# Four ada buffers instead of eight, x loaded first, and a reordered layer norm tail in a conformer trunk layer

### What does this kernel compute?

```python
cs = silu(c)
mod = cs @ ada_w + ada_b
sh1, sc1, g1, sh2, sc2, g2 = split(mod, 6)
h = rms_norm(x, norm1_g) * (1 + sc1) + sh1
a, gt = split(h @ w_in + b_in, 2)
u = a * sigmoid(gt)
u = depthwise_causal_conv(u, w_dw, 31 taps) + b_dw
u = silu(layer_norm(u, ln_g, ln_b))
x = x + g1 * (u @ w_out + b_out)
h = rms_norm(x, norm2_g) * (1 + sc2) + sh2
x = x + g2 * (square(relu(h @ w1)) @ w2)
return rms_norm(x, final_g)
```

### What does the change do?

The ada units of the first stage go through 4 buffers throughout (before: 8 for the first 16 units, two pairs of them in memory that later holds the high and low parts of h). The queue loads c and x first, then the ada units. On VectorE the sums of squares of x come ahead of the ada reductions, and in the loop over chunks the reductions are two units further back. On ScalarE the first four squares come between the pieces of silu(c). In the layer norm, the sum of chunk 14 comes ahead of the convolution taps that TensorE makes for chunk 15, its square earlier on ScalarE, and the filler matmuls between the sums and behind the first spread are gone.

```diff
-ADA0_DEEP = 16
+        late_squares = (pacc, sig)
...
             def load_ada0(a):
-                if a >= 8:
-                    sp.wait_ge(ada_used, a - 7 if a < ADA0_DEEP + 4 else a - ADA0_SLOTS + 1)
-                n = a % 8 if a < ADA0_DEEP else a % 4
-                sp.dma_start(slot0(a), ada[:, a, :]).then_inc(ada0_in[n], 16)
+                if a >= ADA0_SLOTS:
+                    sp.wait_ge(ada_used, a - ADA0_SLOTS + 1)
+                buf, n = adar if home(a) < 2 else raw, home(a)
+                sp.dma_start(buf[:, n:n + 1, :], ada[:, a:a + 1, :]).then_inc(ada0_in[n], 16)
...
-            sp.dma_start(quad[0:1, :], c.rearrange("(a n) -> a n", a=1)).then_inc(c_in, 16)
-            for a in range(4):
-                load_ada0(a)
+            sp.dma_start(csb[0:1, :], c.rearrange("(a n) -> a n", a=1)).then_inc(c_in, 16)
             for i in range(4):
                 load_x(i)
-            load_ada0(4)
-            load_ada0(5)
+            for a in range(3):
+                load_ada0(a)
             sp.dma_start(pr[:, 0:COL["w_dw"]], par[:, 0:COL["w_dw"]]).then_inc(par_in, 16)
             load_unit0(0)
-            load_ada0(6)
+            load_ada0(3)
+            load_ada0(4)
             load_unit0(1)
-            load_ada0(7)
+            for a in range(5, 8):
+                load_ada0(a)
             for q in range(2, A1):
                 for a in range(4 * q, 4 * q + 4):
                     load_ada0(a)
                 load_unit0(q)
...
             pe.wait_ge(s1_done, LATE + 1)
             token_sums(0, 0, s1, True)
+            pe.wait_ge(conv_done, KC - 1)
+            token_sums(0, 0, ch(xb, KC - 2), False)
             pe.wait_ge(glu_done, KC)
...
             token_sums(1, 0, s2, True)
-            keep_busy(2, 6, B0)
-            for c in range(LATE, KC):
-                pe.wait_ge(conv_done, c + 1)
-                last = token_sums(0, 0, ch(xb, c), False)
-                if c == KC - 1:
-                    last.then_inc(mean_in, 1)
-                else:
-                    keep_busy(2, 6, B0)
-                pe.wait_ge(csq_done, c + 1)
-                token_sums(1, 0, sig if c % 2 else sq, False).then_inc(ln_used, 1)
+            pe.wait_ge(csq_done, KC - 1)
+            token_sums(1, 0, late_squares[0], False)
+            pe.wait_ge(conv_done, KC)
+            token_sums(0, 0, ch(xb, KC - 1), False).then_inc(mean_in, 1)
+            pe.wait_ge(csq_done, KC)
+            token_sums(1, 0, late_squares[1], False).then_inc(ln_used, 1)
             pe.wait_ge(mean_done, 1)
             spread(4, 12)
-            keep_busy(2, 6, B0)
             pe.wait_ge(root_done, 2)
             spread(2, 8)
...
+            c_silu(0)
+            for k in range(4):
+                x_square(k)
+            for n in range(1, D // T):
+                c_silu(n)
             preload(ACT.Sqrt)
+            for k in range(4, KC):
+                x_square(k)
...
+            c_square(KC - 2)
             begin_sums(KC - 1)
             side_products(KC - 1)
-            c_square(KC - 2)
...
-            dve.wait_ge(cs_ready, D // T)
-            for a in range(4):
-                ada_reduce(a)
             for i in range(KC // 2):
                 one, two = x_squares[2 * i % 4], x_squares[2 * i % 4 + 1]
                 dve.wait_ge(xsq_done, 2 * i + 2)
                 dve.tensor_tensor(one[:], one[:], two[:], ALU.add).then_inc(pair_done, 1)
-            ada_reduce(4)
+            dve.wait_ge(cs_ready, D // T)
+            for a in range(3):
+                ada_reduce(a)
             inverse(1)
-            ada_reduce(5)
...
             scale_x(0)
+            ada_reduce(3)
             split_lo(0)
             for k in range(KC):
-                a = (6, ADA0, 8)[k] if k < 3 else 2 * k + 4
+                a = (4, ADA0, 6)[k] if k < 3 else 2 * k + 2
                 if a < ADA0:
                     ada_reduce(a)
```

More of the change, by code:

```diff
@@ L91, in trunk_kernel @@
         eps = sb("eps", [P, 1])
-        with ExitStack() as first:
-            sb("hhi_low", [P, KC * T // 2], scope=first)
-            ada_h = sb("ada_h", [P, 2, U], scope=first)
         hhi = sb("hhi", [P, KC * T], F32R)
         xb = sb("xb", [P, KC * T])
-        with ExitStack() as first:
-            sb("hlo_low", [P, KC * T // 2], scope=first)
-            ada_l = sb("ada_l", [P, 2, U], scope=first)
         hlo = sb("hlo", [P, KC * T], F32R)
@@ L148, in trunk_kernel @@
         g2_in = [sem(f"g2_in{i}") for i in range(2)]
-        ada0_in = [sem(f"ada0_in{i}") for i in range(8)]
+        ada0_in = [sem(f"ada0_in{i}") for i in range(ADA0_SLOTS)]
         out_done = sem("out_done")
@@ L233, in wait_raw @@
                 eng.wait_ge(raw_in[q % RAW], 16 * (n + 1) + (16 // RAW) * off)
-        def slot0(a):
-            n = a % 8 if a < ADA0_DEEP else a % 4
-            return (adar, raw, ada_h, ada_l)[n // 2][:, n if n < 4 else n % 2, :]
         def home(a):
@@ L244, in ada_slot @@
         def ada_slot(a):
-            if a < ADA_B:
-                return slot0(a)
             return adar[:, home(a), :] if home(a) < 2 else raw[:, home(a), :]
@@ L251, in wait_ada @@
             if a < ADA_B:
-                n = a // 8 if a < ADA0_DEEP else 2 + (a - ADA0_DEEP) // 4
-                eng.wait_ge(ada0_in[a % 8 if a < ADA0_DEEP else a % 4], 16 * (n + 1))
+                eng.wait_ge(ada0_in[home(a)], 16 * (a // 4 + 1))
             elif a < G2_LATE:
@@ L507, in _ @@
             for n in range(D // T):
-                pe.matmul(ps[:, n, :], ones[0:1, :].to_broadcast([1, P]), quad[0:1, n * T:(n + 1) * T], start=True,
+                pe.matmul(ps[:, n, :], ones[0:1, :].to_broadcast([1, P]), csb[0:1, n * T:(n + 1) * T], start=True,
                           stop=True, skip_group_check=True).then_inc(c_spread, 1)
@@ L687, in h_hi, with c_silu, x_square @@
                 act.activation(ch(hhi, k), src[:], ACT.Copy).then_inc(hhi_done, 1)
-            for n in range(D // T):
+            def c_silu(n):
                 act.wait_ge(c_spread, n + 1)
                 act.activation(csb[:, n * T:(n + 1) * T], ps[:, n, :], ACT.Silu).then_inc(cs_ready, 1)
-            preload(ACT.Sqrt)
-            act.wait_ge(c_spread, D // T)
-            for k in range(KC):
+            def x_square(k):
                 act.wait_ge(x_in[k // 4], 16)
@@ L698, in _ @@
                 act.activation(x_squares[k % 4][:], ch(xb, k), ACT.Square).then_inc(xsq_done, 1)
+            c_silu(0)
[3 more added lines that the diff above has]
+                c_silu(n)
+            preload(ACT.Sqrt)
+            for k in range(4, KC):
+                x_square(k)
             act.wait_ge(xsq_used, KC // 2)
@@ L740, in c_square @@
                 act.wait_ge(conv_done, c + 1)
-                late = c > LATE
-                if not late:
+                if c < LATE:
                     act.wait_ge(s2_done, c + 1)
-                act.activation((sig if late and c % 2 else sq)[:], ch(xb, c), ACT.Square).then_inc(csq_done, 1)
+                out = sq if c < LATE else late_squares[c - LATE]
+                act.activation(out[:], ch(xb, c), ACT.Square).then_inc(csq_done, 1)
             def tap(out, c, j, **kw):
@@ L1102, in _ @@
             chain(dve.scalar_tensor_tensor(st[:, 0:4], ps[:, 0, 0:4], 1.0 / D, st[:, 12:16], ALU.mult, ALU.mult))
-            dve.wait_ge(ln_used, KC - LATE)
+            dve.wait_ge(ln_used, 1)
             chain(dve.scalar_tensor_tensor(st[:, 0:4], ps[:, 1, 0:4], 1.0 / D, st[:, 0:4], ALU.mult, ALU.subtract))
```

### Where does the old version spend its time?

The page is one execution under the profiler, slowest core; times in us unless marked ns, Lnnn a source line. Parts: engine busy times, 40 slices in busy tenths (PEclk is TensorE's granted clock), DMA queues, the critical chain, the costliest instruction groups (busy, mean ns, idle before and its releaser), DMA issues.

```text
span 2019.3 us, 21629 instructions
## 1 busy us (share of the span) xinstructions
PE 1974.2 (98%) x8665; PEld 1617.7 (80%) x8665; DVE 1077.7 (53%) x1167; ACT 675.9 (33%) x749; POOL 260.4 (13%) x145
## 2 busy tenths in 40 slices
PE   6999999999999999999999999999999999999997
PEld 2778888878888888888888888888888888888886
DVE  6989999968899875233233323322322322333244
ACT  5455555453423422321231231132123213212333
POOL 0009999910000000000000000000000000000001
PEclk9999999999999999999999999999999999999999
DMA  9962222238797475222222222222222222222212
GB/s 395 369 263 105 104 83 104 104 125 343 297 414 268 178 298 219 103 86 102 95 93 103 88 99 104 97 90 104 89 98 100 88 103 91 96 104 86 101 63 84
DMA packets 46120, 299.71 MB, mean 148 GB/s; under 512 B 4737, under 2 KB 4993, under 8 KB 11137
## 3 DMA queue, kind: packets, MB, share of 16 engines
q1 hardware_dynamic: 46082, 299.25, 39.5%
HBM read 295.03 MB, written 4.19 MB: 148 GB/s over the span
## 4 chain that ended last, share of the span: by engine, by line
PE 87%; DVE 10%; issue 1%; ACT 1%; POOL 0%; DMA 0%; POOLq 0%; DVEq 0%; ACTq 0%
PE ps L419 57%; PE ps L424 28%; DVE raw L978 2%; DVE adar L978 2%; DVE wlo L1000 2%; DVE ps L1062 1%; PE ps L486 0%; DVE quad L1009 0%; PE ps L545 0%; DVE quad L995 0%; DVE ada_l L978 0%; DVE xb L1166 0%; DVE hlo L984 0%; PE ps L508 0%; PE ps L512 0%
## 5 line engine op out<-in xcount | busy, mean ns | idle before, releaser
L419 PE MATMUL ps<-hlo,whi 128*128 128x512 f32 (+1 forms) x1792 | 650.7, 390 | 10.2 <-DVE hlo L984 10.2
L419 PE MATMUL ps<-hhi,whi 128*128 128x512 f32 (+1 forms) x1792 | 649.0, 389 | 3.4 <-ACT hhi L824 1.0
L667 ACT ACTIVATE whi<-raw 128x2048 fp32r<-128x2048 f32 x176 | 336.3, 1911 | 643.1 <-PE ps L424 637.1
L424 PE MATMUL ps<-hhi,wlo 128*128 128x512 f32 (+1 forms) x1792 | 435.1, 389 | 0.0
L1000 DVE TENSOR_TENSOR wlo<-raw,whi 128x2048 fp32r<-128x2048 f32 x151 | 345.9, 2291 | 119.9 <-ACT whi L667 119.9
L419 PEld LDWEIGHTS ps<-hlo,whi 128*128 128x128 f32 x1792 | 335.4, 188 | 83.3 <-issue 9.7
L419 PE MATMUL ps<-dlo,whi 128*128 128x512 f32 x1024 | 397.1, 389 | 0.0
L419 PE MATMUL ps<-dhi,whi 128*128 128x512 f32 x1024 | 397.0, 389 | 0.0
L419 PEld LDWEIGHTS ps<-hhi,whi 128*128 128x128 f32 x1792 | 336.3, 188 | 75.4 <-issue 1.4
L424 PEld LDWEIGHTS ps<-hhi,wlo 128*128 128x128 f32 x1792 | 336.4, 188 | 70.0
L1261 DVE SCALAR_TENSOR_TENSOR xb<-ps,modb,xb 128x512 f32<-128x512 f32 x128 | 90.3, 746 | 365.2 <-PE ps L424 355.8
(11 more groups left out here) (145 smaller groups left out, 795.9 us busy)
## 6 DMA issues: line engine op xcount, KB each, us to landing
raw<-w SPq DMA_DIRECT2D x176, 1024.0 KB, 4.8
raw<-ada SPq DMA_DIRECT2D x52, 1024.0 KB, 6.6
adar<-ada SPq DMA_DIRECT2D x36, 1024.0 KB, 6.9
xb<-xT SPq DMA_DIRECT2D x8, 1024.0 KB, 11.1
ada_h<-ada SPq DMA_DIRECT2D x4, 1024.0 KB, 14.2
ada_l<-ada SPq DMA_DIRECT2D x4, 1024.0 KB, 17.2
out<-xb SPq DMA_DIRECT2D x10, 256.0 KB, 2.7
out<-xb SPq DMA_DIRECT2D x3, 512.0 KB, 4.4
```

What stands on the lines that cost most here:

```text
L419: return pe.matmul(ps[:, bank, :], whi[:, slot, tile * P:(tile + 1) * P], x, start=first, stop=False, skip_group_check=True)
L424: return pe.matmul(ps[:, bank, :], wlo[:, slot, tile * P:(tile + 1) * P], x, start=False, stop=last, skip_group_check=True)
L667: act.activation(whi[:, q % WS, :], raw_slot(q), ACT.Copy).then_inc(whi_done, 1)
```

### How fast was the old version?

| | before |
|---|---|
| time, median of 3 (range) | 2021.79 us (2021.65 to 2023.55) |
| profiled execution: time, span | 2021.06 us, 2019.3 us |
| TensorE busy | 1974.2 us (98%) |
| VectorE busy | 1077.7 us (53%) |
| ScalarE busy | 675.9 us (33%) |
| GpSimd busy | 260.4 us (13%) |
| chain that ended last | TensorE 87%, VectorE 10%, issue 1%, ScalarE 1% |
| first 50 us, moved by DMA | 395 GB/s |

### What did the forecast say?

VectorE was taken as the limit until the first product ends at about 141 us. Stalls of 23.4 us less gains of 1.6, 2.2 and 2.5 us gave +17 us, so 2039 us, range 2029 to 2047 us.

### Did it help?

The kernel now needs 0.91% more time.

The changed kernel takes 2040.42 us (median of 6 runs, 2039.61 to 2042.29) against 2022.03 us before: +18.4 us, ratio 1.0091 with a 95% interval of 1.0079 to 1.0103.

A forecast was written before the change was run, and what follows sets the result against it.

The forecast's parts named there:

- The main term: VectorE's splits of weight units 2 to 7: a stall of 3.9 us each for late weights, 23.4 us in all.
- The time of the transfer: Weight loads of the first stage: landing about 7.6 us after the slot's release, as two transfers.
- The gains at the start and at the end of the first stage: First stage: VectorE idles 1.6 us less at the start; one reduction, 2.2 us, moves behind chunk 14's low part.
- The layer norm: Layer norm: 8 of the 24 small sums and the fillers leave the tail, a gain of about 2.5 us.

### Why was the prediction right, and where its terms were off?

The forecast was 2039 us, the sum of 23.4 us of new waits less 6.3 us of gains; measured were 2040.42 us. The first stage loads two kinds of units of 1 MiB through one queue: weight units, which ScalarE copies and VectorE then splits, and ada units, which VectorE multiplies and sums (a reduction).

**The main term was right.** The forecast read that weight unit q stands in the in-order queue behind ada unit 4q+3, which now needs the slot of ada unit 4q-1, and that VectorE has 5.6 us of work between that release and the split where it had 13.4 us. It set a stall of 3.9 us for each of six units, 23.4 us. The trace has six waits of VectorE for ScalarE's copy, 3.48 to 4.37 us, 22.7 us in all. They are the main cause of the loss of 18.4 us: with the weight load alone moved two ada units ahead in the queue, all six were gone and the kernel took 2017.19 us, 23.2 us less than the 2040.42 us of the full change. With the reductions alone put back two units ahead, with four buffers and the new queue, they were gone as well, at 2018.86 us. So it is neither the number of buffers by itself nor the DMA rate. In the kernel before, with the reductions alone moved back, only the three units behind four-slot loads waited, 10.85 us, and the time was 2035.72 us (another 4.1 us of that loss stood ahead of the first wait, where VectorE had lost work that filled its gaps).

**The time of the transfer** was taken as 7.6 us from the release to the landing, from 8.0 us in the kernel before less a little. Over the six units it was 7.1 to 8.0 us, for example 7.1 us for unit 3 (the release at 68.0 us, the weights at 75.14 us) and 7.4 us for unit 5. The Trainium skill, "DMA: Bandwidth & Descriptors", section "Anatomy of one DMA — SWDGE (gpsimd) path", fits about 2.0 us of fixed time plus bytes at 436 GB/s to one DMA issued by GpSimd; the two loads of 1 MiB issued together, taken as one, give an estimate of 6.8 us by it. The trace comes near, 6.7 to 7.6 us from the issue of the weights, but here SyncE issues them, so this is no test of the fit.

**The gains at the start and at the end of the first stage** were put at 1.6 us, without a working, and 2.2 us; together they came to 1.25 us: the stage ended 21.45 us later, with 22.7 us of waits. VectorE's row at the first scaled chunk shows a part of it:

```profile
30.30 0.69 DVE L987 TENSOR_TENSOR quad<-xb,ps 128x512 f32<-128x512 f32 x1 [1.88 <-PE ps L486]
```

The sums of squares did come earlier, but VectorE now waits 1.88 us for the spread of the norm, which used to be hidden behind a reduction. By the first wait, VectorE was 0.3 us ahead of where the kernel before would have been with the same reductions done (its split of unit 2 could have started at 60.06 - 4.37 = 55.69 us, against 60.40 us with two reductions of 2.21 us more done). At the end, the forecast took the low part of chunk 14 as the last gate and counted one reduction as moved behind it. The last gate is chunk 15: its shift is the result of the last reduction, and the low part of chunk 15 waited 2.2 us for ScalarE behind that reduction. In the two runs without waits, from the last split to the end of the stage it was 16.54 us with the later reductions and 13.52 us with the old order; two reductions, 4.4 us, were no longer ahead of that split. So the later reductions gained 1.4 us, not 2.2 us. That the two gains, 0.3 and 1.4 us, came to only 1.25 us together leaves some 0.4 us lost around the six waits beyond what the trace lists as waiting.

**The layer norm** was put at 2.5 us. In the profiles it is 3.27 us to the second product; by itself, put into the kernel before, it brought the time from 2022.15 to 2019.13 us, 3.0 us.

That the total came out within 1.4 us is in part luck: the two gains in the first stage were counted 2.6 us too high, and against that the waits came out 0.7 us shorter and the layer norm's gain 0.8 us larger.

**What was not in the sum**: behind the second product, code that the change does not touch lost another 1.6 us in the profiled execution. The products behind the second norm began at 628.17 us instead of 608.35 us, 19.8 us later, where the second product had begun 18.2 us later. Windows around that norm (start:end and length in us; then for TensorE, its weight loads, VectorE, ScalarE and GpSimd the busy us and instructions; then the granted TensorE clock, the DMA share and GB/s), first the kernel before, then the changed one:

```profile
595.00:610.00 15.00, 13.24 (x68) 10.47 (x67) 11.48 (x15) 5.63 (x7) 0.00 (x0) 1.00 0.77 321
```

```profile
613.00:630.00 17.00, 16.09 (x68) 12.99 (x67) 11.88 (x16) 5.88 (x9) 0.00 (x0) 0.80 0.71 288
```

The clock fell there in one execution and not in the other. Of the four other profiles, one lost nothing at this place against the kernel before and three lost 1.0 to 1.9 us; the kernel with the layer norm part alone is among those. What decides it was not tried, so this term stays open. Summed for the profiled execution: 22.7 - 1.25 - 3.3 + 1.6 = 19.8 us, against 20.1 us between the spans. Between the medians there are 18.4 us, and the sum without this term is already 18.2 us: the profiled execution of the kernel before was 1.0 us under the median, that of the changed kernel 0.9 us above it, so most of the 1.6 us seems to belong to these two executions.

### What carries over to other kernels?

When loads share one in-order queue, a load inherits the wait of the load ahead of it. For each load, find the release that the queue waits for, count the work of the consumer between that release and the use, and compare it with transfer plus conversion (here 5.6 us against 7.1 to 8.0 us and 1.9 us); four buffers instead of eight did no harm here once that distance was 13.4 us again (2018.86 us), and moving the load two places ahead in the queue, with nothing else, took 23.2 us off. When a piece of work is moved later to shorten the path of one chunk, look which later chunk needs it: here 1.4 us came of 2.2 us.

### What did the runs show of the hardware?

TensorE's granted clock fell behind the stands that the waits caused. From 76 to 149 us of the changed kernel TensorE stood idle five times for 3.2 to 3.8 us; the eight products behind each stand took 3.5 to 3.8 us, where the eight behind each shorter stand from 60 us on, 0.2 to 1.7 us long, took 2.1 us. In windows of the changed kernel (columns as above):

```profile
90.00:100.00 10.00, 6.19 (x22) 4.63 (x20) 5.92 (x7) 3.81 (x5) 0.00 (x0) 0.83 0.66 277
...
110.00:120.00 10.00, 6.30 (x21) 4.51 (x21) 8.01 (x8) 3.88 (x6) 0.00 (x0) 0.83 0.67 263
```

Between them, the windows from 100 to 110 and from 120 to 130 us are at 1.00. In the kernel before every 10 us window from 50 to 140 us is at 1.00, and so it is with the weights two units earlier, where the waits are gone. The lower level is seen in single products of the changed kernel, behind the last of the five stands:

```profile
148.47 3.78 PE L405 MATMUL ps<-hhi,whi 128*128 128x512 f32 x8 [3.59 <-DVE wlo L992]
...
152.48 0.63 PE L410 MATMUL ps<-hhi,wlo 128*128 128x512 f32 x1
152.90 0.63 PE L405 MATMUL ps<-hlo,whi 128*128 128x512 f32 x1
...
154.85 0.39 PE L410 MATMUL ps<-hhi,wlo 128*128 128x512 f32 x1
155.07 0.40 PE L405 MATMUL ps<-hlo,whi 128*128 128x512 f32 x1
```

They started every 0.43 us from 152.48 to 154.18 us and every 0.23 us from 154.85 us on, the 1.2 GHz and the 2.4 GHz level. The Trainium skill, "TensorE: Matmul & The Clock Gate", Part 1, says that the clock is low unless recent activity releases it; the trace agrees, low behind the five stands and high again in the work that followed. It cost next to nothing in this stage, which ended behind VectorE's last low part: from there to the end it was 5.80 us in the changed kernel and 5.78 us with the weights two units earlier. In the layer norm it shows: the same sums and spreads took 5.5 us at a granted clock of 0.69 and 7.0 us at 0.52.
